# A second set of chunk buffers for the WKV part of a hybrid decoder layer, so that the steps of neighbouring head pairs can be merged

## The chip, the cores and the metric

The kernel runs on the 8 cores of one Trainium2 chip, one program with different data on each core. The metric is the device time in microseconds (us) of the slowest core. The profile is one execution, and it is read on its slowest core. In the trace the engines are PE (TensorE, the matmuls), PEld (its weight loads), DVE (VectorE), ACT (ScalarE), POOL (GpSimd, which here only issues the loads of weights) and SP (SyncE, which issues the other transfers).

## The reference

One decoder layer: two branches, RWKV-7 and RG-LRU, read the same normalized input and are merged by gates. There are 4 prompts of 2048 tokens and 128 running sequences with one new token each; the model width is 2048, and the RWKV branch has 16 heads of 64.

```python
h = rmsnorm(x, norm_g)
z = h @ w_in                                   # 2048 -> 10368
zs = z_sh + rwkv_mu * (z_prev - z_sh)          # token shift
r, k, v = zs[..., :C], zs[..., C:2*C], zs[..., 2*C:3*C]
w = -softplus(-(w_decay0 + tanh(zw) @ w_decay_up)) - 0.5
decay = exp(-exp(w));  a = sigmoid(w_iclr0 + za @ w_iclr_up)
kk = normalized(k * k_k);  k = k * (1 + (a - 1) * k_a)
# per token and head:  y_t = S_t r_t
S_t = S_(t-1) diag(decay_t) + (S_(t-1) (-kk_t)) (kk_t a_t)^T + v_t k_t^T
y = groupnorm(y) * ln_x_g + ln_x_b + sum(r * k * r_k) * v
y_r = (y * silu(z_rg)) @ w_out_rwkv
y_g = (rg_lru(conv(z_lx)) * silu(z_lg)) @ w_out_lru
merged = sigmoid(m_r) * y_r + sigmoid(m_g) * y_g
y = rmsnorm(x + merged @ w_out, final_norm_g)
```

Outputs are y for the prompts and samples, and the last states of the shift, the WKV matrix S, the convolution and the LRU.

## The kernel before

Each core has one half (1024 tokens) of one prompt and 16 of the running sequences. It makes four passes over 512 tokens each. Passes 0 and 1 run over the half before its own and only bring up the states (not "full"); passes 2 and 3 run over its own half and give outputs ("full"); pass 3 takes the 16 sample tokens along as columns 512 to 527. A pass is: `stage_x` (load four tiles of x of 128 tokens, normalize each with ScalarE, transpose into hT), one projection for the low-rank parts, the WKV loop over 8 head pairs, 8 LRU blocks, and in full passes 16 merge blocks and `final_stage` (multiply by w_out, add x, normalize, store).

The WKV part of a head pair is cut into generators, whose steps end at a `yield`:

- `part1`: loads three weight blocks and projects r, k, v (`zmm`, 128x512 matmuls into a pair of PSUM banks), the shift, the decay, the normalized kk, and the exponentials of the cumulated decay; all into slots of the work area WA. It has about 30 steps, 44 in pass 3.
- `part2`: first builds the chunk operands from these slots (ARz, KBz, KB3), then transposes them (TOK), forms the 64x64 products inside a chunk (MSK, MSB), and inverts a triangular 64x64 matrix for each of 8 chunks and 2 heads in 5 levels of squaring (XA, YA, XBt, YBt) with updates of the inverse Q (QA, QB) between them. A level is 16 or 32 matmuls of 64x64 and copies by VectorE and ScalarE from PSUM, and the next level needs these copies.
- `chain`: the recurrence over 8 chunks; each is 3 steps (4 in full passes): products with the state, a copy to WS by ScalarE, the product with the inverse and a copy to US by VectorE, the new state Hf by VectorE and Hball by ScalarE, and in full passes the output y in bank 4 (`BY`).
- `post`: only in full passes: group norm of y, the gate's projection, and in pass 3 the state update of the samples (five broadcast steps with f32 matmuls).

```python
def interleave(a, b, ra=1, rb=1):
    alive = [[g, r] for (g, r) in ((a, ra), (b, rb)) if g is not None]
    while alive:
        for item in list(alive):
            g, r = item
            try:
                for _ in range(r):
                    next(g)
```

`interleave` takes a few steps of each generator in turn, and so sets the order in which the instructions are written. Each engine runs its instructions in this order. `Prog.add` records for each instruction the names (tokens) of the buffers that it reads and writes, and puts in a wait on a semaphore wherever another engine's last use of a token has to come first. All instructions are emitted by one line, L150, so the trace is read by tiles and times, not by lines. PSUM's 8 banks are handed out in rotation: zpair (0,1) and (2,3) for projections, nbr 5, 6, 7 for most others, nbr2 4 to 7 for the levels of part2. The work area WA has 24 slots (W0 to W23) of 528 columns, f32. XT are two buffers of one x tile each. WB are four buffers for weight blocks, which `zblock` loads on POOL's queue.

Of the kernel before, what the change touches and what calls it, by code (L numbers as in the profile page):

```python
# [163 lines left out]
def build(passes):  # L164
# [426 lines left out]
    def part2(hp, ps):  # L591
        samples, full = ps["samples"], ps["full"]
        EX, tEX = CL, tCL
        for h2_ in range(2):
            r_ = rows[h2_]
            add("dve", I("tensor_tensor", out=ARz[h2_][r_, :, 0:64], in0=c3(AV)[r_], in1=c3(EX)[r_], op=ALU.mult),
                reads=[tAV, tEX, "AR3"], writes=["AR3"])
            add("dve", I("tensor_tensor", out=ARz[h2_][r_, :, 64:128], in0=c3(Rt)[r_], in1=c3(EP)[r_], op=ALU.mult),
                reads=[tR, tEP, "AR3"], writes=["AR3"])
            yield  # L600
# [598 lines left out]
```

How the kernel before makes its waits and increments, by code:

```python
    def emit(self):  # L76
# [41 lines left out]
        sig = {}  # L118
        ecount = {e: 0 for e in self.eng}
        esem = {e: [] for e in self.eng}
        dsem = {}
        nwait = 0
        for i, op in enumerate(ops):
            E = op["eng"]
            h = self.eng[E]
            for d in waits[i]:
                sm, val = sig[d]
                h.wait_ge(sm, val)
                nwait += 1
            inst = op["fn"](h) if op["fn"] is not None else None
            if op["dma"] is not None:
                key = op["dma"]
                if key not in dsem:
                    dsem[key] = self._sem("d_" + str(key))
                inst.then_inc(dsem[key], 16)
                sig[i] = (dsem[key], 16 * op["dn"])
            elif need_sig[i]:
                c = ecount[E]
                ep = c // EPOCH
                while len(esem[E]) <= ep:
                    esem[E].append(self._sem("e_%s_%d" % (E, len(esem[E]))))
                inst.then_inc(esem[E][ep], 1)
                ecount[E] = c + 1
                sig[i] = (esem[E][ep], c % EPOCH + 1)
        self.stats = dict(nops=len(ops), nwait=nwait, nsem=self.nsem, sigs=dict(ecount))
```

## Time and profile before

| what | value |
|---|---|
| median of two timed runs | 4748.26 us (4739.81 and 4756.71) |
| the profiled execution's own time | 4748.45 us |
| its span on the slowest core (core 5) | 4747.2 us |
| spans of the 8 cores | 4725.9 to 4747.2 us |
| busy: TensorE, VectorE, ScalarE, GpSimd | 2808.0, 1782.1, 1498.1, 363.1 us |
| mean granted TensorE clock by core | 0.67 to 0.68 |

Busy times are sums over the span, so no engine is busy throughout. The clock is in parts of full speed: 0.50 and 1.00 are its two levels, and a mean between them is a mixture over the stretch. The profiled execution agrees with the median of the runs.

### The profile page before, as it was taken

The numbers are of one execution on the slowest core, as the hardware profiler recorded it, in microseconds if no ns is written. First come the engines' busy times: TensorE is split into PE (matmuls) and PEld (weight loads), VectorE is DVE, ScalarE is ACT, GpSimd is POOL, SyncE is SP. The second block draws the span as 40 slices with busy tenths as digits, with TensorE's granted clock in tenths as the row PEclk, the third lists the DMA queues.
The fourth block names the chain that finished last, engine by engine and source line by source line (L and its number), as shares of the span: only waits on it lengthen the run. The fifth ranks groups of instructions, "written<-read, shape, count | busy, mean of one in ns | idle before, by whom it ended". The sixth has DMA issues, their size and how long they took to land.

```text
span 4747.2 us, 60435 instructions; the slowest of 8 cores (4725.9 to 4747.2 us)
## 1 busy us (share of the span) xinstructions
PE 2808.0 (59%) x21743; PEld 1629.9 (34%) x21743; DVE 1782.1 (38%) x3279; ACT 1498.1 (32%) x2872; POOL 363.1 (8%) x354
## 2 busy tenths in 40 slices
PE   3655554365565435665665697356656666555984
PEld 1434332143433213433333235233332333322453
DVE  3444343343434334433343311234443444433123
ACT  3333334433333343333334400232222232244101
POOL 1000000000000000000000122000000000001320
PEclk8565656656565666666666789666666666577997
DMA  6121212412121231222123899622111222036994
GB/s 98 14 27 14 27 14 23 66 14 27 14 27 14 23 49 17 20 27 24 19 19 33 95 117 131 113 30 27 19 23 23 23 23 27 14 41 81 119 126 70
DMA packets 645535, 203.23 MB, mean 43 GB/s; under 512 B 640421, under 2 KB 640606, under 8 KB 640782
## 3 DMA queue, kind: packets, MB, share of 16 engines
q0 software_dynamic: 605472, 153.64, 34.6%
q1 hardware_dynamic: 39774, 45.75, 3.1%
q8 instruction: 181, 2.97, 0.3%
q14 instruction: 108, 0.88, 0.1%
HBM read 339.63 MB, written 13.47 MB: 74 GB/s over the span
## 4 chain that ended last, share of the span: by engine, by line
PE 39%; DVE 25%; ACT 16%; issue 10%; DMA 7%; DVEq 1%; ACTq 0%; SPq 0%; POOL 0%; POOLq 0%
PE pb L150 39%; DVE s_WA L150 10%; ACT s_WA L150 8%; DMA s_WB<-w_in 4%; ACT L150 3%; DVE s_QA L150 2%; DVE s_QB L150 2%; DVE s_ARz L150 1%; DVE s_Hf L150 1%; DVE s_MSK L150 1%; ACT s_ARENA L150 1%; DVE s_KB L150 1%; ACT s_TOK L150 1%; DVE s_YA L150 1%; DVEq L128 1%
## 5 line engine op out<-in xcount | busy, mean ns | idle before, releaser
L150 PE MATMUL pb<-s_hT,s_WB 128*128 128x512 bf16 (+1 forms) x4944 | 1078.5, 368 | 45.2 <-DMA s_WB<-w_in 39.1
L150 PEld LDWEIGHTS pb<-s_hT,s_WB 128*128 128x128 bf16 x4944 | 412.9, 106 | 559.4 <-issue 304.0
L150 POOL DMA_DIRECT2D s_WB<-w_in x228 | 261.3, 1146 | 4081.5 <-PE pb L150 4081.3
L150 PE MATMUL pb<-s_WA,s_onesblk 128*128 128x512 f32 (+1 forms) x384 | 307.4, 936 | 282.1 <-DVE s_WA L150 186.7
L150 ACT ACT_TABLE_LOAD x200 | 256.6, 1283 | 136.0 <-DVE s_WA L150 83.2
L150 DVE TENSOR_TENSOR s_WA<-pb,s_WA 128x128 f32<-128x128 f32 (+2 forms) x264 | 103.9, 394 | 514.7 <-ACT s_WA L150 345.7
L150 DVE CAST s_US<-pb 64x128 bf16<-64x128 f32 x256 | 71.9, 281 | 487.0 <-PE pb L150 487.0
L150 PEld LDWEIGHTS pb<-s_WA,s_onesblk 128*128 128x128 f32 x384 | 102.8, 304 | 414.6 <-issue 414.5
L150 DVE SCALAR_TENSOR_TENSOR s_WA<-s_WA,s_pvec 128x511 f32<-128x511 f32 (+1 forms) x212 | 159.1, 750 | 187.0 <-ACT s_WA L150 175.7
L150 ACT CAST s_Hball<-s_Hf 128x64 bf16<-128x64 f32 x288 | 70.4, 245 | 498.8 <-DVE s_Hf L150 498.3
L150 ACT ACTIVATE s_WA<-pb 128x512 f32<-128x512 f32 (+1 forms) x168 | 77.2, 459 | 442.2 <-PE pb L150 436.7
L150 ACT ACTIVATE s_WA<-s_WA 128x512 f32<-128x512 f32 (+1 forms) x256 | 158.3, 630 | 130.1 <-DVE s_WA L150 124.7
L150 ACT CAST s_WS<-pb 64x128 bf16<-64x128 f32 x256 | 65.0, 254 | 405.9 <-PE pb L150 405.9
L150 PE MATMUL pb<-s_XCB,s_GXW 128*128 128x512 bf16 (+1 forms) x40 | 18.8, 511 | 292.7 <-ACT s_XCB L150 292.7
L150 DVE TENSOR_TENSOR s_WA<-s_WA 128x512 f32<-128x512 f32 (+2 forms) x184 | 123.4, 670 | 167.0 <-ACT s_WA L150 162.5
L150 PE MATMUL pb<-s_Hball,s_ARz 128*64 128x64 bf16 x512 | 124.8, 244 | 93.7 <-ACT s_Hball L150 93.7
L150 PE MATMUL pb<-s_ARz,s_KBz 128*64 128x128 bf16 x1024 | 126.7, 285 | 89.0 <-DVE s_MSK L150 50.6
L150 DVE SCALAR_TENSOR_TENSOR s_Hf<-pb,s_DLt,s_HDL 128x64 f32<-128x64 f32 x256 | 72.5, 283 | 282.5 <-PE pb L150 212.5
L150 ACT CAST s_YA<-pb 64x512 bf16<-64x512 f32 x96 | 55.7, 580 | 374.0 <-PE pb L150 374.0
L150 PE MATMUL pb<-s_WS,s_QB 64*64 64x64 bf16 x512 | 69.3, 224 | 164.8 <-ACT s_WS L150 123.5
L150 PE MATMUL pb<-s_WB,s_ARENA 128*128 128x128 bf16 (+1 forms) x2304 | 141.3, 225 | 32.0 <-DVE s_WA L150 20.2
L150 PE MATMUL pb<-s_TOK,s_MSK 64*64 64x64 bf16 x512 | 122.9, 240 | 58.3 <-ACT s_WA L150 29.0
(184 smaller groups left out, 5096.6 us busy)
## 6 DMA issues: line engine op xcount, KB each, us to landing
s_WB<-w_in POOLq DMA_DIRECT2D x228, 512.0 KB, 7.3
s_WB<-wout POOLq DMA_DIRECT2D x32, 512.0 KB, 10.1
s_XT<-xprev SPq DMA_DIRECT2D x8, 1024.0 KB, 6.3
s_XT<-xown SPq DMA_DIRECT2D x8, 1024.0 KB, 5.2
s_WB<-worw POOLq DMA_DIRECT2D x32, 256.0 KB, 7.7
s_WB<-wolru POOLq DMA_DIRECT2D x32, 256.0 KB, 7.6
s_WA<-xown SPq DMA_DIRECT2D x8, 1024.0 KB, 9.9
yp<-s_XT SPq DMA_DIRECT2D x8, 1024.0 KB, 4.0
```

What stands on the lines that cost most here:

```text
L128: h.wait_ge(sm, val)
L150: return lambda e: getattr(e, method)(*args, **kw)
```

## The change

The loop is written anew. What `part2` builds from the work area is split off as `part2_build`. The loop runs one head pair further ahead: while the chain of pair hp runs, part2 works on hp+1 and part1 on hp+2, and post on hp-1. For that, ARz, TOK, MSK, MSB, the inverse (TTb, a new copy) and DLt exist twice, by parity of hp. Post's projection now goes to banks 5 to 7 in one step, and in full passes part2's levels rotate over banks 5, 6, 7 rather than 4 to 7, since bank 4 holds the chain's y at the same time.

Space in SBUF is made for this: WA has 22 slots rather than 24; the two x buffers XT lie inside WA (W0 to W3 and W3 to W7); `final_stage` holds three tiles at a time rather than five, and therefore runs over all of w_out for the first three tiles and again for the rest. The lines of the diff that matter:

```diff
-    XT = [sb("XT%d" % i, [128, D], F32) for i in range(2)]
-    NW = 24
+    NW = 22
+    XT = [WA[:, 0:D], WA[:, D:2 * D]]
+    xtt = [wtoks(0, D), wtoks(D, 2 * D)]
-    ARz = [sb("ARz%d" % i, [128, NCH, 128], BF16) for i in range(2)]
+    ARzP = [[sb("ARz%d_%d" % (p_, i), [128, NCH, 128], BF16) for i in range(2)] for p_ in range(2)]
+    TOKP = [sb("TOK_%d" % p_, [64, 3, NCH, 128], BF16) for p_ in range(2)]
+    MSKP = [sb("MSK_%d" % p_, [64, 16, 128], BF16) for p_ in range(2)]
+    MSBP = [sb("MSB_%d" % p_, [64, 16, 128], BF16) for p_ in range(2)]
+    TTbP = [sb("TTb_%d" % p_, [64, 16, 64], BF16) for p_ in range(2)]
...
         for (tt, m) in tiles:
             bx = tt % 2
-                add("sp", I("dma_start", out=XT[bx][:], in_=src[row0 + tt * 128:row0 + (tt + 1) * 128, :]),
-                    writes=["XT%d" % bx], dma="XT%d" % bx)
+                add("sp", I("dma_start", out=XT[bx][:, :], in_=src[row0 + tt * 128:row0 + (tt + 1) * 128, :]),
+                    writes=xtt[bx], dma="XT%d" % bx)
...
+        nbq = nbr if full else nbr2
...
-                bQ = nbr2.next()
+                bQ = nbq.next()
...
-        TTref[0], TTref[1] = Q, Qt
+        add("act", I("copy", out=TTbP[par][:], in_=Q[:]), reads=[Qt], writes=["TTp%d" % par])
+        yield
...
-        pair = zpair.next()
-        yield from zmm_g(slot_rg, pair, samples, hT, "hT")
+        pair = pairr.next()
+        for _ in zmm_g(slot_rg, pair, samples, hT, "hT"):
+            pass
...
+        FG, fgt = WA[:, 4 * D:5 * D], wtoks(4 * D, 5 * D)
+        YB, ybt = WA[:, 3 * D:4 * D], wtoks(3 * D, 4 * D)
+        add("sp", I("dma_start", out=FG[:, :], in_=fng_d.partition_broadcast(128)), writes=fgt, dma="FG")
+        for grp in (tiles_all[0:3], tiles_all[3:]):
+            for i_, (t, m) in enumerate(grp):
+                OUTB[t] = WA[:, i_ * D:(i_ + 1) * D]
...
         run_g(part1(0, ps))
+        part2_build(0, ps)
         run_g(part2(0, ps))
+        run_g(part1(1, ps))
         for hp in range(8):
-            interleave(chain(hp, ps), part1(hp + 1, ps) if hp < 7 else None, 1, 2)
-            interleave(post(hp, ps), part2(hp + 1, ps) if hp < 7 else None)
+            if hp + 1 < 8:
+                part2_build(hp + 1, ps)
+            interleave((chain(hp, ps), 1),
+                       (part2(hp + 1, ps) if hp + 1 < 8 else None, 2),
+                       (part1(hp + 2, ps) if hp + 2 < 8 else None, 2),
+                       (post(hp - 1, ps) if hp >= 1 else None, 1))
+            if full:
+                add("act", I("copy", out=YT[:, 0:PT], in_=pb[BY][:, 0:PT]), reads=[pbt(BY)], writes=[tYT])
+        run_g(post(7, ps))
```

Before, in TensorE's queue in pass 0, the end of the first level of part2 and the start of the second:

```order
L150 MATMUL pb<-s_XA,s_YA 64x64
L150 MATMUL pb<-s_YA,s_XA 64x64
L150 MATMUL pb<-s_QA,s_YA 64x64 x16
L150 MATMUL pb<-s_XBt,s_YBt 64x64
L150 MATMUL pb<-s_YBt,s_XBt 64x64
```

The same place of the changed kernel; s_hT and s_WB are the projection of part1, s_MSK, s_TOK, s_Hball and s_ARz the start of a chunk of the chain:

```order
L150 MATMUL pb<-s_YA,s_XA 64x64
L150 MATMUL pb<-s_QA,s_YA 64x64 x16
L150 MATMUL pb<-s_hT,s_WB 128x512 x4
L150 MATMUL pb<-s_TOK,s_MSK 64x64
L150 MATMUL pb<-s_Hball,s_ARz_0 64x64
L150 MATMUL pb<-s_TOK,s_MSK 64x64
L150 MATMUL pb<-s_Hball,s_ARz_1 64x64
L150 MATMUL pb<-s_XBt,s_YBt 64x64
```

Between the update of Q and the next level there now stand 4 matmuls of the projection and a step of the chain. Before, in SP's queue, the stores and loads around the end of pass 2 (s_WA<-xown are the x tiles of the final stage, yp the outputs, s_XT<-xown the x tiles of pass 3; in brackets the semaphores waited for):

```order
L150 DMA s_WA<-xown 128x2048 [waits e_dve_0,e_act_0]
L150 DMA s_WA<-xown 128x2048 [waits e_dve_0,d_OUTB0]
L150 DMA s_WA<-xown 128x2048 [waits e_act_0,e_dve_0,d_OUTB1]
L150 DMA s_WA<-xown 128x2048 [waits e_dve_0,e_act_0,d_OUTB2]
L150 DMA s_XT<-fng 128x2048
L150 DMA yp<-s_XT 128x2048 [waits e_dve_0] x4
L150 DMA s_XT<-xown 128x2048 [waits d_o_yp]
L150 DMA s_XT<-xown 128x2048
L150 DMA s_XT<-xown 128x2048 [waits d_XT0,e_act_0]
```

The same place of the changed kernel:

```order
L150 DMA s_WA<-fng 128x2048 [waits e_act_0,e_dve_0]
L150 DMA s_WA<-xown 128x2048
L150 DMA s_WA<-xown 128x2048 [waits d_OUTB0]
L150 DMA s_WA<-xown 128x2048 [waits d_OUTB1]
L150 DMA yp<-s_WA 128x2048 [waits e_dve_0] x3
L150 DMA s_WA<-xown 128x2048
L150 DMA yp<-s_WA 128x2048 [waits e_dve_0]
L150 DMA s_WA<-xown 128x2048
L150 DMA s_WA<-xown 128x2048 [waits d_XT0,e_act_0]
L150 DMA s_WA<-xown 128x2048 [waits d_XT1,e_act_0]
```

The fourth x tile of the final stage now stands behind the stores of the first three, and each x tile of pass 3 after the first waits for ScalarE (e_act_0), where before the first two were loaded without it.

## Rows read from the trace of the kernel before

**Rows 1.** The page: part 1, busy time by engine, and part 4, the chain.
```profile
PE 2808.0 (59%) x21743; PEld 1629.9 (34%) x21743; DVE 1782.1 (38%) x3279; ACT 1498.1 (32%) x2872; POOL 363.1 (8%) x354
...
PE 39%; DVE 25%; ACT 16%; issue 10%; DMA 7%; DVEq 1%; ACTq 0%; SPq 0%; POOL 0%; POOLq 0%
```

**Rows 2.** Timeline of POOL, weight loads in passes 0, 2, 3: start, length.
```profile
152.52 1.14 POOL L150 DMA_DIRECT2D s_WB<-w_in  x1 [61.04 <-PE pb L150]
...
647.06 1.14 POOL L150 DMA_DIRECT2D s_WB<-w_in  x1 [71.59 <-PE pb L150]
...
1927.68 1.15 POOL L150 DMA_DIRECT2D s_WB<-w_in  x1 [32.13 <-PE pb L150]
...
2422.29 1.14 POOL L150 DMA_DIRECT2D s_WB<-w_in  x1 [31.59 <-PE pb L150]
...
3281.70 1.14 POOL L150 DMA_DIRECT2D s_WB<-w_in  x1 [99.33 <-PE pb L150]
...
4103.29 1.14 POOL L150 DMA_DIRECT2D s_WB<-w_in  x1 [101.55 <-PE pb L150]
```

**Rows 3.** Windows, pass 0: part2, projections, tail, chain alone, part1 alone, last chain.
```profile
core 5: us, PE busy (x) PEld busy (x) DVE busy (x) ACT busy (x) POOL busy (x), PEclk, DMA share, GB/s
275.40:307.50 32.10, 20.82 (x280) 18.63 (x281) 18.01 (x28) 9.98 (x15) 0.00 (x0) 0.50 0.01 2
307.50:325.20 17.70, 17.69 (x96) 7.63 (x96) 4.82 (x12) 4.79 (x16) 2.29 (x2) 0.82 0.49 47
325.20:343.40 18.20, 4.97 (x25) 2.14 (x24) 5.86 (x12) 9.90 (x18) 1.14 (x1) 0.66 0.44 42
343.40:352.80 9.40, 3.79 (x29) 2.46 (x29) 2.13 (x7) 2.78 (x10) 0.00 (x0) 0.50 0.00 0
81.90:106.80 24.90, 10.11 (x40) 3.86 (x37) 7.47 (x12) 13.49 (x23) 3.43 (x3) 0.70 0.91 84
717.00:747.20 30.20, 12.91 (x114) 8.82 (x115) 7.90 (x22) 6.04 (x26) 0.00 (x0) 0.50 0.00 1
```

**Rows 4.** Timeline of TensorE, chain alone; in brackets the idle time before.
```profile
343.80 0.23 PE L150 MATMUL pb<-s_Hball,s_ARz 128*64 128x64 bf16 x1 [3.01 <-ACT s_Hball L150]
...
344.94 0.28 PE L150 MATMUL pb<-s_WS,s_QB 64*64 64x64 bf16 x2 [0.53 <-ACT s_WS L150]
...
347.01 0.23 PE L150 MATMUL pb<-s_Hball,s_ARz 128*64 128x64 bf16 x1 [0.94 <-ACT s_Hball L150]
```

**Rows 5.** Groups of instructions by form on ScalarE: busy, mean ns, idle before.
```profile
L150 ACT COPY s_TOK<-pb 64x1024 bf16<-64x1024 bf16 x96 | 92.1, 1004 | 108.5 <-PE pb L150 108.1
```

**Rows 6.** Windows: chain alone, post with part2 (pass 2); one period (pass 3).
```profile
1961.40:1976.30 14.90, 7.32 (x57) 4.99 (x57) 2.27 (x8) 3.03 (x13) 0.00 (x0) 0.50 0.00 0
1976.80:2014.70 37.90, 27.04 (x292) 18.13 (x291) 24.21 (x38) 16.64 (x26) 1.14 (x1) 0.64 0.16 15
3290.00:3427.00 137.00, 89.38 (x607) 48.48 (x606) 60.19 (x99) 38.28 (x89) 4.56 (x4) 0.61 0.20 24
```

**Rows 7.** Timeline of ScalarE and of SP's queue around stage_x, passes 1 and 3.
```profile
884.56 1.91 ACT L150 ACTIVATE s_ARENA<-s_XT 128x2048 bf16<-128x2048 f32 x1
...
887.47 2.00 ACT L150 ACTIVATE s_ARENA<-s_XT,s_rstd 128x2048 bf16<-128x2048 f32 x1 [0.36 <-DVE s_rstd L150]
...
3031.46 15.98 SPq L150 DMA_DIRECT2D s_XT<-xown  x4
...
3037.05 1.91 ACT L150 ACTIVATE s_ARENA<-s_XT 128x2048 bf16<-128x2048 f32 x1 [12.97 <-DMA s_XT<-xown]
```

**Rows 8.** Windows: final stage's blocks and tail, pass 2.
```profile
2933.00:2988.00 55.00, 50.67 (x876) 50.24 (x873) 15.98 (x55) 0.00 (x0) 15.99 (x14) 0.97 1.30 119
2988.00:3031.00 43.00, 1.44 (x26) 1.26 (x23) 11.31 (x15) 10.10 (x13) 1.14 (x1) 0.56 0.61 133
```

**Rows 9.** Timeline of ScalarE, the final stage's tail in pass 2.
```profile
3002.38 1.91 ACT L150 ACTIVATE s_XT<-s_WA 128x2048 f32<-128x2048 f32 x1 [10.40 <-DMA yp<-s_XT]
...
3012.17 1.91 ACT L150 ACTIVATE s_XT<-s_WA 128x2048 f32<-128x2048 f32 x1 [7.23 <-DMA yp<-s_XT]
```

More of the change, by code:

```diff
@@ L264, in build @@
     YBt = sb("YBt", [64, 16, 64], BF16)
+    Y1 = YBt
     QA = sb("QA", [64, 16, 64], BF16)
@@ L351, in build @@
     for i_ in range(2):
-        add("dve", I("memset", ARz[i_][:], 0.0), writes=["AR3"])
+        for p_ in range(2):
+            add("dve", I("memset", ARzP[p_][i_][:], 0.0), writes=["AR3p%d" % p_])
         add("dve", I("memset", KBz[i_][:], 0.0), writes=["KBz"])
@@ L589, in c3, with part2_build @@
         return t[:, 0:PT].rearrange("p (c l) -> p c l", l=64)
-    def part2(hp, ps):
+    def part2_build(hp, ps):
         samples, full = ps["samples"], ps["full"]
+        par = hp % 2
+        ARz, tAR = ARzP[par], "AR3p%d" % par
+        DLt, tDL = DLtP[par], "DLt%d" % par
         EX, tEX = CL, tCL
[L594 to L600, printed above, removed]
         add("dve", I("tensor_tensor", out=KB3[:, :, 0:64], in0=c3(KM), in1=c3(EM), op=ALU.mult),
@@ L617, in part2 @@
                 reads=[tLOGD, tSMP], writes=[tSMP])
-        yield
+    def part2(hp, ps):
+        samples, full = ps["samples"], ps["full"]
+        par = hp % 2
+        ARz, tAR = ARzP[par], "AR3p%d" % par
+        TOK, MSK, MSB = TOKP[par], MSKP[par], MSBP[par]
+        tTOK = ["TOK%dp%d" % (i_, par) for i_ in range(3)]
+        tMSK, tMSB = "MSKp%d" % par, "MSBp%d" % par
+        nbq = nbr if full else nbr2
         for i3 in range(3):
@@ L688, in part2 @@
             for g in range(2):
-                bX = nbr2.next() if not last else None
-                bY = nbr2.next()
+                bX = nbq.next() if not last else None
+                bY = nbq.next()
                 for q in range(8):
@@ L1003, in final_stage @@
         row0 = ps["row0"]
-        tiles = [(tt, 128) for tt in range(4)] + ([(4, NS)] if samples else [])
-        def otoks(t):
-            return [wt[i] for i in range((t * D) // NCOLMAX, ((t + 1) * D - 1) // NCOLMAX + 1)]
-        OUTB = [WA[:, t * D:(t + 1) * D] for t in range(5)]
-        for (t, m) in tiles:
-            if t < 4:
-                add("sp", I("dma_start", out=OUTB[t][:, :], in_=src[row0 + t * 128:row0 + (t + 1) * 128, :]),
-                    writes=otoks(t), dma="OUTB%d" % t)
-            else:
-                add("sp", I("dma_start", out=OUTB[t][0:NS, :], in_=xs_d[:, :]), writes=otoks(t),
-                    dma="OUTB%d" % t)
@@ L1016, in final_stage @@
-        FG = XT[1]
-        add("sp", I("dma_start", out=FG[:], in_=fng_d.partition_broadcast(128)), writes=["XT1"], dma="XT1")
-        for cb in range(16):
-            slot = zblock(cb * 128, samples, wsrc=wout_d)
-            for (t, m) in tiles:
-                b = nbr.next()
-                c0 = t * 128
-                for j in range(16):
-                    add("pe", I("matmul", pb[b][0:m, 0:128], lhsT=MT[:, j, c0:c0 + m], rhs=WB[slot][:, j, :],
-                                start=(j == 0), stop=(j == 15)), reads=["ARENA1", "WB%d" % slot],
-                        writes=[pbt(b)])
-                add("dve", I("tensor_tensor", out=OUTB[t][0:m, cb * 128:(cb + 1) * 128], in0=pb[b][0:m, 0:128],
-                             in1=OUTB[t][0:m, cb * 128:(cb + 1) * 128], op=ALU.add),
-                    reads=[pbt(b)] + otoks(t), writes=otoks(t))
```

182 lines of the change are left out of this document (105 added, 77 removed).

## Prediction

> **What bounds the kernel now.** I read the page first: TensorE is busy for 59% of the span, and of the chain that ended last it holds 39%, VectorE 25% and ScalarE 16% [rows 1]. No engine is full, so the time lies in hand-overs between engines, and the question is in which stage. The starts of the weight loads give the beat of the WKV loop: (647.06 - 152.52) / 6 = 82.4 us for one head pair in pass 0, (2422.29 - 1927.68) / 5 = 98.9 in pass 2 and (4103.29 - 3281.70) / 6 = 136.9 in pass 3 [rows 2]. Seven such periods in each pass make about 575, 575, 690 and 960 us, some 2800 of the 4747: the change works on the right part. Next I cut one period of pass 0 into its stages [rows 3]. The build takes 4.6 us (from the end of the chain to the first part2 matmul, VectorE alone). Part2 takes 32.1 us with TensorE busy for 20.8, at a granted clock of 0.50. Chain with part1's projections takes 17.7 us with TensorE full, clock 0.82. Part1's tail with the chain takes 18.2 us with TensorE busy for only 5.0, and the last three chunks of the chain, alone, 9.4 us with 3.8 busy. These chunks follow each other every 3.2 us (343.80, 347.01) and each is matmul, copy, matmul, copy, TensorE standing 0.5 to 3.0 us before a piece [rows 4]. TensorE is thus idle for 35 of 82 us while another head pair's work could run.
>
> **Passes 0 and 1, the loop.** The changed loop merges chain (1 step a round), part2 of the next pair (2 steps) and part1 of the one after (2 steps). Chain has 24 steps, part2 20, part1 about 30. So rounds 1 to 10 hold all of part2, part1's projections and 10 chain steps; rounds 11 to 15 part1's tail and 5 chain steps; the last 9 chain steps, three chunks, stay alone as now. My sum for a period: build 4.6, as now, since it stands ahead of the merged part; rounds 1 to 10; tail 18.2, as now; chain alone 9.4. For rounds 1 to 10 TensorE's own work is the bound: 20.8 + 17.7 [rows 3] and 10 chain steps at 3.8 / 9 = 0.42 us, 4.2, together 42.7 if the clock stays as it was stage by stage. If part2's half-clock work ran at full clock it would shrink by up to 10, to 32. I take 39, nearer to the upper end, because every part2 level still ends in a copy before the next can start. The period is then 4.6 + 39 + 18.2 + 9.4 = 71 us, with bounds 64 and 76 from the clock alone and 82 if nothing is hidden.
> A pass now takes 7 x 82.4 + 30.2 (the last chain alone, [rows 3]) = 607 us for the loop. After: part1 of pair 1 stands alone ahead of the loop, 24.9 us by part1 of pair 0 [rows 3], which is a loss since chain of pair 0 hid it; six full periods, 426; one in which chain 6 meets only part2 of pair 7, 4.6 + 32.1 + 4 for the chain's steps between, and 14 chain steps left at 1.06, 56 in all; and chain 7, 30.2. That is 537, a gain of 70 in each pass, **140** for two. The 32 added copies of the inverse (64x1024; the nearest row is the 1.0 us of ScalarE's copies of that shape, [rows 5]) lie inside the rounds: ScalarE is busy for 10.0 of 32.1 us of part2 [rows 3]. Without that cover they would cost 32.
>
> **Pass 2.** Post of the pair before now joins the rounds too. Today post and part2 together take 37.9 us with TensorE busy for 27.0, against 36.7 for build and part2 in pass 0, and the chain alone takes 14.9 [rows 3, 6]. In the rounds: 27.0 + 17.7 + 5 for ten chain steps is 50, of which I take 45 with some gain of clock; 4.6 build, 18 tail, and 17 of the 32 chain steps alone at 4.05 us a chunk of four steps, 17. That is 85. Against it stands that part2's levels, which have four PSUM banks in passes 0 and 1, get only banks 5, 6 and 7 here, shared with the chain, the reductions, and post's projection. About 20 bank hand-overs in part2 become waits. A hand-over in the chain leaves TensorE idle for 0.53 to 0.94 us [rows 4]; at 0.5 this is 10 us. I take 95, bounds 85 and 105. The loop is now 7 x 98.9 + 42 = 734 us, after it 28 (part1 of pair 1 alone) + 6 x 95 + 75 (the period without part1, some 20 less) + 42 (chain 7, eight chunks at 4.05, and post 7) = 715: **19** gained (bounds 79 and -41).
>
> **Pass 3.** A period holds 137.0 us with TensorE busy for 89.4 [rows 6], so 47.6 idle, and post's sample steps hold part of it. By the sums above 11 of 35 idle us are recovered in pass 0, and 4 of 35 in pass 2. I take 10 here, a period of 127, bounds 115 and 138. Loop now 7 x 136.9 + 83 = 1041 (chain 7, then post 7 for 50); after 32 (part1, with more steps) + 6 x 127 + 92 (the period without part1) + 75 (chain 7 with post 6) + 50 = 1011: **30** gained (bounds 102 and -36).
>
> **What pays for the buffers: loading x.** The two x buffers now lie in the work area and share one of its slots, W3, so the load of a tile waits until ScalarE has read the tile before, on SP's queue, and no tile can be loaded before the last LRU block or the last store has left the area. Now pass 1 has its tiles ready: a tile takes from 884.56 to 887.47 + 2.00, 4.9 us, and the next starts at once [rows 7]. In pass 3 the first tile shows the load: issue 3031.46, ScalarE starts 3037.05, 5.6 us [rows 7]. Serial, four tiles cost 4 x (5.6 + 4.9) = 42 us against 21, so +21 in passes 1 and 2; +18 in pass 3, where the first load is not hidden today either; about +15 in pass 0. Nothing else can run then, since the transposes need the tiles. Together **+75** (bounds 50 and 90).
>
> **The final stage.** It now runs in two groups of tiles, and reads all of w_out for each, 64 blocks of 512 KB rather than 32. Now a block takes 64 matmuls at 50.67 / 876 = 58 ns, 3.7 us, while 119 GB/s come in [rows 8]. With 48 matmuls a block would need 2.8 us of TensorE, but the load then decides; I take 3.7 for both groups, bounds 2.8 and 4.4 (512 KB at 119 GB/s). Group 1 is then as long as the stage is now (59). Then its three tiles are normalized at 9.8 us each (3002.38 to 3012.17, [rows 9]); the x tile of group 2 is queued behind their three stores on SP: 2 x 9.8 + 5.2 (the third tile up to its store) + 5.6 = 30 us. Until then TensorE can fill three banks and four weight buffers stand loaded, 7 of the 16 blocks; the other 9 take 33, the last tile with its store 10. So 59 + 73 against 59 + 43 (the tail of today, [rows 8]), **+30** in pass 2. In pass 3, where a block has 80 matmuls today, group 1 takes 59 against 75, and two tiles end group 2: 59 + 83 against 75 + 5 x 9.8, **+18**. Sum +48, bounds 20 and 85.
>
> **The sum.** 4748 (the profiled execution took 4748.45, the median of the runs is 4748.26) - 140 - 19 - 30 + 75 + 48 = **4682 us**, 1.4% faster.
>
> **Rival 1, the clock.** In part2 alone, TensorE busy 65%, the granted clock is 0.50; in the projections, TensorE full, 0.82 on average, and in the final stage of pass 2, busy 92%, it is 0.97 [rows 3, 8]. If merged rounds leave it few pauses, it goes to 2.4 GHz there: rounds 1 to 10 take 32 rather than 39, the period 64, twelve periods save 84 more. In passes 2 and 3 some 5 a period might add 60, though the three banks speak against it. I count half: 4682 - 84 - 30 = **4568**. For it: the half-clock level work is the longest stage. Against: each level still waits for two copies.
> The Trainium skill, page "TensorE: Matmul & The Clock Gate", section "Why this matters for your kernels", asks for TensorE to be kept continuously busy so that it gets and keeps the full clock; the row of the final stage agrees, and by that rule the time would be this rival's.
> The same page's section "A second HAM failure mode: psum-queue depth-cycling" tells the opposite of a kernel whose matmuls cycle through PSUM banks with small pauses: the clock swings and throughput falls. Part2's 0.50 at 65% busy fits it, and by it the rounds would stay at 42.7, 12 x 3.7 more, which makes 4726.
>
> **Rival 2, slower: TensorE's queue in order.** The place is rounds 1 to 10. If a part2 step at the queue's head waits for its bank or its copy, the projection and chain matmuls behind it wait too. Fully in series a round would be 2 x 1.7 (32.1 us over 19 steps) + 1.8 + 1.06 = 6.2 us, 62 rather than 39, and the period 94. With the rest as in the sum, a period of 71 + 66 / 12 = 76.5 is where the gain of the loop no longer pays for the 123 us of loads and second pass: a quarter of the way to the serial case. At periods of 77, 100 and 132 us the gains are 68, -11 and 0: 4748 - 57 + 123 = **4814**. At half the way, 82, it would pass 4870. For it: three banks in the full passes, and hand-overs in every level. Against: in pass 2 post already goes beside part2 at almost no cost [rows 3, 6].
>
> **Rival 3, the costs alone are smaller or larger.** If group 2 of the final stage and the x tiles overlap better than worked out (20 and 50), the forecast becomes 4629; at their upper ends (85 and 90) 4734. This is inside the forecast's case.
>
> **Chances.** Forecast case, 4620 to 4740: 0.55. Rival 1: 0.2. Rival 2, with larger stalls in it: 0.25. The range for 8 in 10 cuts off the ends of both rivals: 4560 to 4820. What a measurement here can tell from no change is about 2%, 95 us: 4653 and 4843. Faster by more: rival 1 and about a third of the forecast's case, 0.38. Slower by more: the worse half of rival 2, 0.12. Within: 0.5.
>
> **What the profile after should show.** Weight loads of pass 0 come every 71 us (64: rival 1; 77 or more: rival 2). The rounds show a granted clock over 0.6 and TensorE busy over 75%. In stage_x the four Squares lie some 10.5 us apart, not 5. The w_out loads count 64, and between two groups there is a gap of about 30 us with little TensorE work. TensorE's total of busy time hardly changes; more table loads on ScalarE, or level groups waiting over 1 us each in passes 2 and 3, would prove the sum wrong.

## The result and the profile after

The changed kernel takes 4949.68 us (median of 11 runs, 4942.69 to 4987.3) against 4751.11 us (median of 10 runs): a ratio of 1.0414, 95% interval 1.0385 to 1.0443. It is 4.1% slower, outside the range of the forecast. The profiled execution spans 4965.0 us on its slowest core, 217.8 more than before. This execution took 17 us more than the median run, and its slowest core, 7, belongs to a die whose cores ran at a lower mean clock (0.65, against 0.67 on cores 0 to 3), so that the loop of pass 2, 769 us below, takes 761 on those. Its page, parts 1 and 4:

```profile
PE 2862.9 (58%) x21743; PEld 1628.8 (33%) x21743; DVE 1772.5 (36%) x3281; ACT 1533.8 (31%) x2906; POOL 398.9 (8%) x386
...
PE 40%; DVE 19%; ACT 19%; issue 11%; DMA 10%; DVEq 1%; ACTq 0%; SPq 0%; POOL 0%; POOLq 0%
```

Against [rows 1] the work is nearly the same: TensorE 55 us more, VectorE 10 less, ScalarE 36 more. Of the chain, DMA's share has gone from 7 to 10% and ScalarE's from 16 to 19, and VectorE's has fallen from 25 to 19. So most of the added time is in waits, and the question is again in which stage. ScalarE's timeline has an instruction at each border of a stage. The ends of passes 0 and 2 (the copy of the inverse, then the first copy of the state by the chain; a Square opens a tile in `stage_x` and in the final stage; the tanh is that of the low-rank part; s_XCB belongs to the first LRU block):

```profile
157.27 1.04 ACT L150 COPY s_TTb<-s_QB 64x1024 bf16<-64x1024 bf16 x1 [4.92 <-DVE s_QB L150]
...
189.82 0.24 ACT L150 CAST s_Hball<-s_Hf 128x64 bf16<-128x64 f32 x1
...
1654.57 1.91 ACT L150 ACTIVATE s_ARENA<-s_WA 128x2048 bf16<-128x2048 f32 x1 [6.56 <-DMA s_WA<-xown]
...
1664.44 1.91 ACT L150 ACTIVATE s_ARENA<-s_WA 128x2048 bf16<-128x2048 f32 x1 [4.95 <-DMA s_WA<-xown]
...
1709.82 0.63 ACT L150 ACTIVATE s_LWD<-s_WA 64x512 bf16<-64x512 f32 x1
...
1813.64 0.24 ACT L150 CAST s_Hball<-s_Hf 128x64 bf16<-128x64 f32 x1
...
2582.46 0.62 ACT L150 CAST s_XCB<-s_WA 128x512 bf16<-128x512 f32 x1 [4.30 <-DVE s_WA L150]
...
3004.64 1.91 ACT L150 ACTIVATE s_WA<-s_WA 128x2048 f32<-128x2048 f32 x1 [82.81 <-DVE s_WA L150]
...
3034.17 1.91 ACT L150 ACTIVATE s_WA<-s_WA 128x2048 f32<-128x2048 f32 x1 [8.67 <-DMA yp<-s_WA]
...
3101.59 1.91 ACT L150 ACTIVATE s_WA<-s_WA 128x2048 f32<-128x2048 f32 x1 [64.86 <-DVE s_WA L150]
...
3116.29 1.91 ACT L150 ACTIVATE s_ARENA<-s_WA 128x2048 bf16<-128x2048 f32 x1 [12.14 <-DMA s_WA<-xown]
```

The tiles of `stage_x` lie 9.9 us apart and wait for their load, where a tile took 4.9 and the next started at once ([rows 7]). With the same marks in both traces (the last merge block by VectorE's last write to the merged tile) the stages are, in us, before and after:

| stage | pass 0 | pass 1 | pass 2 | pass 3 |
|---|---|---|---|---|
| first Square to tanh | 48.6, 56.3 | 42.2, 57.6 | 43.0, 55.2 | 47.9, 64.6 |
| tanh to first chain (part1, build and part2 of pair 0; after: part1 and build of pair 1 too) | 57.8, 90.7 | 57.4, 89.5 | 60.6, 103.8 | 65.2, 113.1 |
| first chain to first LRU block (the loop) | 616.4, 527.6 | 615.6, 533.8 | 749.5, 768.8 | 1046.5, 1050.9 |
| LRU, and merge blocks in full passes | 121.1, 128.3 | 120.7, 127.9 | 344.3, 340.3 | 380.2, 385.1 |
| last merge to the next pass or the end | | | 125.5, 193.6 | 170.3, 235.0 |

Passes 0 and 1 are shorter by 41 and 27 us from first Square to first Square; passes 2 and 3 are longer by 139 each. In full passes the loop gives nothing back for the longer start, and the final stage costs 68 and 65 us. The beat of the loop, from the weight loads on POOL after, as [rows 2]:

```profile
201.66 1.14 POOL L150 DMA_DIRECT2D s_WB<-w_in  x1 [30.98 <-PE pb L150]
...
566.95 1.14 POOL L150 DMA_DIRECT2D s_WB<-w_in  x1 [43.35 <-PE pb L150]
...
1921.68 1.14 POOL L150 DMA_DIRECT2D s_WB<-w_in  x1 [54.93 <-PE pb L150]
...
2344.55 1.14 POOL L150 DMA_DIRECT2D s_WB<-w_in  x1 [54.97 <-PE pb L150]
...
3431.84 1.14 POOL L150 DMA_DIRECT2D s_WB<-w_in  x1 [74.93 <-PE pb L150]
...
3998.46 1.14 POOL L150 DMA_DIRECT2D s_WB<-w_in  x1 [71.57 <-PE pb L150]
```

(566.95 - 201.66) / 5 = 73.1 us in pass 0 (82.4 before), (2344.55 - 1921.68) / 4 = 105.7 in pass 2 (98.9), (3998.46 - 3431.84) / 4 = 141.7 in pass 3 (136.9). The period fell where the levels have four banks and rose where they have three; that the banks are the cause is tested below. In pass 2, TensorE's groups of the levels over three periods (2026.59 to 2344.55); the idle time ahead of them stands behind the last bar:

```profile
L150 PE MATMUL pb<-s_QA,s_YA 64*64 64x64 bf16 x144 | 10.0, 232 | 7.4 <-DVE s_XBt L150 7.4
L150 PE MATMUL pb<-s_YA,s_XA 64*64 64x64 bf16 x96 | 9.7, 215 | 6.5 <-ACT s_XBt L150 6.5
...
L150 PE MATMUL pb<-s_QB,s_YBt 64*64 64x64 bf16 x96 | 7.2, 237 | 3.3 <-DVE s_XA L150 3.3
...
L150 PE MATMUL pb<-s_YBt,s_MSB 64*64 64x64 bf16 x48 | 4.8, 214 | 3.9 <-ACT s_XA L150 3.8
```

A product of YA and XA doesn't read XBt: by the kernel's tokens, what ties it to the copy to XBt is the bank which that copy empties and the product is to fill. All eight groups of the levels together stand idle 35.8 us, 11.9 a period. The final stage of pass 2 on TensorE:

```profile
3049.35 5.09 PE L150 MATMUL pb<-s_WB,s_ARENA 128*128 128x128 bf16 x64 [31.81 <-DVE s_WA L150]
3062.76 1.86 PE L150 MATMUL pb<-s_WB,s_ARENA 128*128 128x128 bf16 x16 [8.32 <-DMA s_WB<-wout]
3065.67 1.87 PE L150 MATMUL pb<-s_WB,s_ARENA 128*128 128x128 bf16 x16 [1.04 <-DMA s_WB<-wout]
...
3099.24 1.86 PE L150 MATMUL pb<-s_WB,s_ARENA 128*128 128x128 bf16 x16 [6.77 <-DMA s_WB<-wout]
```

Between the groups of tiles TensorE stands for 31.8 us, then four blocks run at once (the loaded buffers), and nine more come at the pace of their loads: (3099.24 - 3062.76) / 8 = 4.6 us a block.

### The profile page after: what moved, and what is told of

Read it like the earlier page. It is cut to its first block, busy times and chain, and to the rows that moved or that the text cites. A ratio compares the mean times of both kernels' runs of the same rounds, so it can differ in the third digit from the quotient of the medians.

```text
span 4965.0 us, 60068 instructions; the slowest of 8 cores (4918.9 to 4965.0 us)
## 1 busy us (share of the span) xinstructions
PE 2862.9 (58%) x21743; PEld 1628.8 (33%) x21743; DVE 1772.5 (36%) x3281; ACT 1533.8 (31%) x2906; POOL 398.9 (8%) x386
## 4 chain that ended last, share of the span: by engine, by line
PE 40%; DVE 19%; ACT 19%; issue 11%; DMA 10%; DVEq 1%; ACTq 0%; SPq 0%; POOL 0%; POOLq 0%
PE pb L150 40%; DVE s_WA L150 10%; ACT s_WA L150 7%; ACT L150 4%; DMA s_WB<-wout 3%; DMA s_WB<-w_in 2%; DMA s_WA<-xown 2%; DVE s_Hf L150 1%; ACT s_ARENA L150 1%; ACT s_KBz L150 1%; DVE s_YBt L150 1%; DMA s_WA<-xprev 1%; DVE s_QB L150 1%; ACT s_Hball L150 1%; DVE s_US L150 1%
## 5 line engine op out<-in xcount | busy, mean ns | idle before, releaser
L150 PE MATMUL pb<-s_hT,s_WB 128*128 128x512 bf16 (+1 forms) x4944 | 1161.4, 392 | 25.1 <-DMA s_WB<-w_in 15.4
L150 PEld LDWEIGHTS pb<-s_hT,s_WB 128*128 128x128 bf16 x4944 | 440.4, 110 | 620.1 <-issue 459.8
L150 PE MATMUL pb<-s_WA,s_onesblk 128*128 128x512 f32 (+1 forms) x384 | 291.8, 894 | 232.3 <-DVE s_WA L150 135.4
L150 ACT ACTIVATE s_WA<-s_WA 128x512 f32<-128x512 f32 (+2 forms) x265 | 175.3, 673 | 496.3 <-DVE s_WA L150 444.2
L150 DVE TENSOR_TENSOR s_WA<-pb,s_WA 128x128 f32<-128x128 f32 (+1 forms) x240 | 91.4, 382 | 602.7 <-ACT s_WA L150 344.3
L150 PE MATMUL pb<-s_WB,s_ARENA 128*128 128x128 bf16 (+1 forms) x2304 | 167.2, 242 | 197.0 <-DVE s_WA L150 107.8
L150 PEld LDWEIGHTS pb<-s_WB,s_ARENA 128*128 128x128 bf16 (+1 forms) x2304 | 155.9, 108 | 208.6 <-issue 207.0
L150 ACT COPY s_WA<-pb 128x512 f32<-128x512 f32 (+1 forms) x181 | 91.1, 508 | 262.5 <-PE pb L150 261.4
L150 PE MATMUL pb<-s_WS,s_TTb 64*64 64x64 bf16 x512 | 73.1, 233 | 149.8 <-ACT s_WS L150 115.0
L150 PEld LDWEIGHTS pb<-s_Hball,s_ARz 128*64 128x64 bf16 x512 | 63.2, 123 | 282.9 <-issue 258.7
## 6 DMA issues: line engine op xcount, KB each, us to landing
s_WB<-wout POOLq DMA_DIRECT2D x64, 512.0 KB, 12.9
```

The source lines that it names most:

```text
L150: return lambda e: getattr(e, method)(*args, **kw)
```

## The experiments

Each was timed beside the kernel before; ratios are to it. The table gives the two stages of the WKV part by the marks above, tanh to first chain and loop, for the runs that bear on them, on the slowest core of each:

| run | pass 0 | pass 1 | pass 2 | pass 3 | ratio |
|---|---|---|---|---|---|
| before | 57.8, 616.4 | 57.4, 615.6 | 60.6, 749.5 | 65.2, 1046.5 | 1 |
| after | 90.7, 527.6 | 89.5, 533.8 | 103.8, 768.8 | 113.1, 1050.9 | 1.0414 |
| e3 | 90.7, 527.6 | 89.5, 529.5 | 62.7, 788.8 | 67.4, 1057.9 | 1.0329 |
| e4 | 89.8, 530.1 | 89.5, 529.5 | 96.0, 680.8 | 111.3, 1045.6 | 1.0255 |
| e5 | 96.1, 584.8 | 95.6, 577.4 | 103.4, 757.9 | 113.0, 1050.1 | 1.0662 |
| e9 | 90.7, 527.6 | 91.3, 534.1 | 62.7, 791.0 | 67.4, 1102.9 | 1.0423 |
| e11 | 89.4, 526.4 | 93.6, 531.7 | 62.7, 761.2 | 67.5, 1061.2 | 1.0302 |
| e8 | 89.4, 530.0 | 91.0, 529.5 | 96.0, 684.4 | 112.4, 1043.4 | 0.9800 |
| e7 | 89.4, 530.9 | 90.5, 524.4 | 96.5, 684.4 | 67.7, 1096.2 | 0.9826 |
| e10 | 89.4, 526.3 | 91.1, 524.7 | 96.5, 684.6 | 113.0, 994.5 | 0.9696 |
| e12 | 76.7, 528.7 | 76.0, 532.6 | 83.2, 680.6 | 102.6, 1049.5 | 0.9715 |
| e13 | 74.6, 500.3 | 78.9, 516.0 | 83.9, 685.6 | 96.4, 998.7 | 0.9476 |

**e1, x buffers in slots of their own.**

```diff
-    XT = [WA[:, 0:D], WA[:, D:2 * D]]
-    xtt = [wtoks(0, D), wtoks(D, 2 * D)]
+    XO = [11 * NCOLMAX, 15 * NCOLMAX]
+    XT = [WA[:, o:o + D] for o in XO]
+    xtt = [wtoks(o, o + D) for o in XO]
```

> The changed kernel with one edit: the two x buffers lie in slots W11 to W14 and W15 to W18 of the work area, so that they share no slot and lie outside what the LRU blocks use. Theory A (loading x in series, without a load ahead, costs 20 us a pass): the four Squares of passes 0, 1, 2 come 5 us apart again instead of 10, and the time falls by 55 to 75 us, from 1.041 of the kernel before to about 1.027. Rival (the loads are not what the passes wait for, the transposes or the weight loads would end as late): under 20 us.

Measured: 1.0293 (1.0264 to 1.0322), 1.2 points or 57 us less than the changed kernel. ScalarE's timeline in pass 1 of this run, second and third tile:

```profile
829.59 1.91 ACT L150 ACTIVATE s_ARENA<-s_WA 128x2048 bf16<-128x2048 f32 x1
...
835.33 1.91 ACT L150 ACTIVATE s_ARENA<-s_WA 128x2048 bf16<-128x2048 f32 x1 [0.83 <-DMA s_WA<-xprev]
```

They are 5.7 us apart again. Theory A holds: by the marks all of the 75 us of loading x are gone. They don't all reach the total, because in this execution the last merge to the next pass took 208.8 and 250.3 us, 15 more than in the changed kernel. Part of the new slots is that of the final stage's buffers, but this explains little: from the last tile's Square to the next pass's first it is 16.6 us rather than 14.7. Runs that change neither the slots nor the final stage (e3, e4, e9, e11) took 207 to 218 and 245 to 251 there, so the stage varies by this much from run to run; why is not shown.

**e2, the final stage in one go.**

```diff
...
-        for grp in (tiles_all[0:3], tiles_all[3:]):
+        H32 = hT[:].rearrange("p a b -> p (a b)").bitcast(F32)
+        FG, fgt = H32[:, 0:D], ["hT"]
+        YB, ybt = H32[:, D:2 * D], ["hT"]
+        for grp in (tiles_all,):
```

> The changed kernel with the final stage over all tiles at once, w_out read once, its output tile and the norm weights in the buffer of hT. Theory A (the second reading of w_out and the late x tile cost 65 us in each full pass): the time falls by 110 to 135 us, to about 1.015 of the kernel before. Rival (the full passes lose their time in the WKV loop, and the final stage costs the 48 us that the prediction gave it): 40 to 60 us, to about 1.030.

Measured: 1.0138 (1.011 to 1.0167), 2.8 points or 131 us less. The last merge to the next pass takes 125.9 and 172.0 us, nearly as in the kernel before (125.5 and 170.3). Theory A holds. TensorE's timeline in pass 2 of this run shows the blocks without the gap of 31.8 us:

```profile
2944.63 19.92 PE L150 MATMUL pb<-s_WB,s_ARENA 128*128 128x128 bf16 x304 [8.64 <-DVE s_WA L150]
...
2967.60 19.63 PE L150 MATMUL pb<-s_WB,s_ARENA 128*128 128x128 bf16 x320 [3.05 <-DMA s_WB<-wout]
```

**e3, the full passes in the old order.**

```diff
-        nbq = nbr if full else nbr2
+        nbq = nbr2
...
+        if full:
+            for hp in range(8):
+                interleave((chain(hp, ps), 1), (part1(hp + 1, ps) if hp < 7 else None, 2))
+                add("act", I("copy", out=YT[:, 0:PT], in_=pb[BY][:, 0:PT]), reads=[pbt(BY)], writes=[tYT])
+                if hp < 7:
+                    part2_build(hp + 1, ps)
+                interleave((post(hp, ps), 1), (part2(hp + 1, ps) if hp < 7 else None, 1))
```

> The changed kernel, but in the two full passes with the order of the kernel before (chain with part1, then post with part2, levels on four banks); passes 0 and 1 stay merged, all the double buffers and copies stay. Theory A (in the full passes the merged order itself loses, 62 us in pass 2 and 52 in pass 3 with the lonely part1): periods of 99 and 137 us again, and the time falls by about 110 us, to 1.018. Rival (the copies, the new slots or a lower clock slow the full passes, not the order): periods stay near 105 and 141, and under 30 us are won.

Measured: 1.0329 (1.0306 to 1.0353), 40 us less, between theory and rival. The lonely part1 is gone (62.7 and 67.4), but the loops are longer than before the change, in pass 2 by 39 us and in pass 3 by 11. So something in the new code slows even the old order; e9 and e11 look for it.

**e4, five banks for the levels in pass 2.**

```diff
+    nbr5 = Rot([5, 1, 6, 3, 7])
...
-        nbq = nbr if full else nbr2
+        nbq = nbr if samples else (nbr5 if full else nbr2)
```

> The changed kernel, but in pass 2 part2's levels rotate over five PSUM banks, 5, 1, 6, 3, 7 (1 and 3 are idle there, since only pass 3 has sample columns), rather than three. Theory A (bank hand-overs make the period 106 us): it falls to 93 to 97, the time by 55 to 75 us in all, to about 1.028. Rival (the queue in order: what the levels wait for is their own copies and the work ahead of them): the period stays over 102 us and under 25 us are won.

Measured: 1.0255 (1.0223 to 1.0286), 75 us less, and all of it in pass 2. POOL's weight loads, and the groups of the levels over three periods (1897.68 to 2178.42), of this run:

```profile
1897.68 1.14 POOL L150 DMA_DIRECT2D s_WB<-w_in  x1 [55.90 <-PE pb L150]
...
2269.59 1.14 POOL L150 DMA_DIRECT2D s_WB<-w_in  x1 [54.43 <-PE pb L150]
```

```profile
L150 PE MATMUL pb<-s_YA,s_XA 64*64 64x64 bf16 x96 | 7.9, 200 | 1.5 <-ACT s_WA L150 1.0 <-DVE s_US L150 0.5
...
L150 PE MATMUL pb<-s_QA,s_YA 64*64 64x64 bf16 x144 | 7.3, 197 | 3.7 <-ACT s_XBt L150 1.4 <-DVE s_US L150 0.9 <-DVE s_QA L150 0.7
L150 PE MATMUL pb<-s_QB,s_YBt 64*64 64x64 bf16 x96 | 5.6, 215 | 0.0
...
L150 PE MATMUL pb<-s_YBt,s_MSB 64*64 64x64 bf16 x48 | 4.0, 206 | 0.0
```

The period is (2269.59 - 1897.68) / 4 = 93.0 us, 12.7 less. Nearly all waits of these four groups for a copy that they don't read are gone; the eight groups stand 16.8 us, 5.6 a period. The 6.3 us saved are half of the 12.7. The other half is TensorE's own work, as the windows over the same three periods show, after and in this run (columns as in [rows 3]):

```profile
2026.59:2344.55 317.96, 196.98 (x1495) 111.67 (x1495) 118.68 (x216) 106.35 (x214) 13.70 (x12) 0.60 0.21 21
```

```profile
1897.68:2178.42 280.74, 178.19 (x1496) 101.64 (x1495) 118.39 (x216) 106.49 (x214) 13.69 (x13) 0.66 0.24 23
```

For the same matmuls it is busy 197.0 and 178.2 us, 6.3 a period less, at a mean granted clock of 0.66 rather than 0.60. (On cores 1 to 5 after, the same periods hold 194.2 us at 0.61, so there it is 5.4 a period.) Theory A holds. The Trainium skill, page "TensorE: Matmul & The Clock Gate", section "A second HAM failure mode: psum-queue depth-cycling", tells of a kernel whose small pauses between groups of matmuls, as it cycles through PSUM banks, make the clock swing and cost throughput; these rows agree as far as means between the two levels can show it.

**e5, three banks in passes 0 and 1 too.** The edit is `nbq = nbr` in all passes.

> The changed kernel with part2's levels on three banks (5, 6, 7) rather than four in passes 0 and 1 as well; nothing else is changed. Theory A (too few banks is what the merged order pays with, as the run with five banks in pass 2 suggests): the periods of passes 0 and 1 go from 73 to 80 or more us, their loops from 530 to about 590, and the time up by 80 to 140 us, to about 1.065. Rival (pass 2 gained from banks 1 and 3 for some reason of its own, such as its chain's y in bank 4): within 20 us of the changed kernel.

Measured: 1.0662 (1.0603 to 1.0721), 118 us more. POOL's loads in pass 0 of this run:

```profile
290.93 1.15 POOL L150 DMA_DIRECT2D s_WB<-w_in  x1 [42.62 <-PE pb L150]
...
617.97 1.14 POOL L150 DMA_DIRECT2D s_WB<-w_in  x1 [42.46 <-PE pb L150]
```

The period is 327.04 / 4 = 81.8 us, nearly that before the change. One bank less takes the gain of the merged order away. Theory A holds, with a bank taken away as with banks added.

**e9 and e11, what slows the old order.** e9 is e3 with `part2_build` cut into steps and interleaved with post; e11 is e9 with post's projection as before:

```diff
-        pair = pairr.next()
-        for _ in zmm_g(slot_rg, pair, samples, hT, "hT"):
-            pass
+        pair = zpair.next()
+        yield from zmm_g(slot_rg, pair, samples, hT, "hT")
```

> As the run with the full passes in the old order, but with the build of the chunk operands again interleaved with post, as in the kernel before, rather than standing alone ahead of post. Theory A (the 39 us by which pass 2's loop was longer there than in the kernel before are 7 lonely builds of 4.6 us and 8 copies of the inverse of 1.0): the loop of pass 2 goes from 789 back to 750 to 760 and the time to about 1.020. Rival (the double buffers or new slots cost something in the old order as well): it stays over 780.

> As the run with the full passes in the old order and the build interleaved with post, and the projection of post again in banks 0 to 3, four matmuls a step, as in the kernel before. Theory A (what made the old order slower there than in the kernel before is that post's projection is issued in one piece and no longer fills part2's pauses): pass 2's loop goes from 791 to 750 to 765 us, pass 3's from 1103 to 1050 to 1070, the time to about 1.022. Rival (the copies of the inverse or the order of the build): pass 2's loop stays over 780.

Measured: e9 1.0423 (1.0375 to 1.0471), a miss: the loop of pass 2 stays at 791.0, and that of pass 3 is 45 us longer than in e3, which no run here explains. e11 1.0302 (1.0286 to 1.0317): the loops fall to 761.2 and 1061.2, as expected, though the whole stays above the expected 1.022. So in the old order post's projection as the change has it costs 30 us a pass or more. The edit changes two things, one piece or steps and banks 5 to 7 or 0 to 3; which of them costs the time was not taken apart. The other 12 to 15 us over the kernel before are near the eight copies of the inverse (8.3 by 1.04 us each) and were not taken apart either.

**e8 and e7, the three edits together.** e8 is e1, e2 and e4 at once; e7 is that with pass 3 in the old order.

> The changed kernel with three of the edits at once: x buffers in slots of their own, the final stage in one go, five banks in pass 2. Theory A (three separate costs, which add): 1.041 - 0.012 - 0.028 - 0.016 = 0.986 of the kernel before, faster by 1.4%. Rival (they hide one another, x loads behind the final stage above all): over 0.995.

> The three edits at once, and pass 3 in the order of the kernel before (chain with part1, then post with build and part2 on four banks). Theory A (in pass 3, where no idle bank is left, the merged order costs the 48 us of the lonely part1 and gains nothing in its periods): 45 us less than with the three edits, about 0.976. Rival (pass 3's merged order is not what it loses by): within 10 us of the three edits.

Measured: e8 0.9800 (0.9738 to 0.9862), against 0.986 expected: the costs add. In e8 the last merge to the next pass takes 117.6 and 172.1 us, so nothing of e1's longer final stage is left. e7 0.9826 (0.9762 to 0.9889), a miss: the old order saves 45 us ahead of the loop and loses 53 in it, with post's projection in one piece and in banks 5 to 7, as in e9.

**e10, five banks in pass 3.** It is e8 with this edit (lines against the changed kernel):

```diff
+    nbr3s = Rot([5, 2, 6, 3, 7])
+    zpair1 = Rot([(0, 1)])
...
-            pair = zpair.next()
+            pair = (zpair1 if samples else zpair).next()
...
-        nbq = nbr if full else nbr2
+        nbq = nbr3s if samples else (nbr5 if full else nbr2)
```

> The three edits, and in pass 3 five banks for part2's levels (5, 2, 6, 3, 7), won by giving part1's three projections one pair of banks (0 and 1) rather than two in turn. Theory A (the bank shortage is what the merged order loses by in pass 3 too): the loop of pass 3 goes from 1043 us to 960 to 1000, and the time from 0.980 of the kernel before to about 0.967. Rival (pass 3 is bound by the sample steps of post, which the merge only moves): the loop stays over 1025 us.

Measured: 0.9696 (0.9679 to 0.9713); pass 3's loop is 994.5 us, 49 less than in e8. Theory A holds: the bank shortage was what the merged loop lost by in pass 3 as well. The 113.0 us ahead of the loop stay.

**e12 and e13.** e12 is e8 with `interleave((part2(0, ps), 1), (part1(1, ps), 2))` ahead of the loop; e13 is e10 and e12 with six banks (4, 1, 5, 3, 6, 7) for the levels in passes 0 and 1.

> The three edits, and part1 of pair 1 merged with part2 of pair 0 ahead of the loop, rather than alone behind it. Theory A (the lonely part1 costs 33 to 45 us a pass, nothing hides it): the stretch from the low-rank projection to the first chain falls from 90 to about 65 us in passes 0 and 1 and by 25 or more in passes 2 and 3, the time to about 0.960. Rival (part2 and part1 side by side only slow each other): under 10 us a pass.

> The last two edits together, and six banks (4, 1, 5, 3, 6, 7) rather than four for the levels in passes 0 and 1. Theory A (each level group waits for a bank, so more banks still help): the loops of passes 0 and 1 fall from 530 to about 500 us, and the time goes to 0.935 to 0.95. Rival (four banks are enough, since a level has two groups of two banks): those loops stay within 8 us of 530, and the time is 0.945 to 0.96.

Measured: e12 0.9715 (0.9699 to 0.973): 10 to 15 us a pass, between theory (25) and rival (under 10). e13 0.9476 (0.9458 to 0.9495), 4512 us: faster than both kernels by 5.2 and 9.0%. With six banks the loops of passes 0 and 1 took 500.3 and 516.0 us on the slowest core; on cores 0 to 3 of the same execution they took 497 to 500 and 503 to 504, against 526 to 528 and 524 to 527 on those cores in e8. So Theory A holds; the total alone, which lies in both ranges, would not tell it from its rival.

## Why the prediction was wrong, step by step

The forecast was 283 us short, and no error made up for another: 34 us lie in the loops of passes 0 and 1, 82 in pass 2, 82 in pass 3 and 85 in the final stage. The step that failed is the merged rounds of the full passes, counted as TensorE's own work without idle time, and in pass 3 without the three banks; the second group of the final stage was sized too short beside it.

| term of the sum | predicted | measured (spans of the profiled runs) |
|---|---|---|
| loading x | +75 | +75: pass 0 starts 8.3 later, LRU to next pass 7.2 and 7.2, Square to tanh 7.7, 15.4, 12.2, 16.7 |
| loops of passes 0 and 1, with the lonely part1 | -140 | -106: 32.9 - 88.8 and 32.1 - 81.8 |
| pass 2, the same | -19 | +63: 43.2 + 19.3 |
| pass 3, the same | -30 | +52: 47.9 + 4.4 |
| final stage | +48 | +133: 68.1 + 64.7 |
| sum | -66 | +217, and 1 in LRU and merge |

- **What bounds it, and the merged rounds of passes 0 and 1.** Right in mechanism; the loops gave 106 of the 140 us. The period is 73.1 us for 71, within the bounds (whose upper end, 76, should be 74.9 by its own parts: 4.6 + 42.7 + 18.2 + 9.4). The rounds of one period, from the first matmul of part2 to the copy of its inverse, in pass 0 and in pass 2 of the changed kernel (columns as in [rows 3]):

```profile
262.42:305.08 42.66, 34.84 (x378) 21.53 (x379) 23.51 (x42) 14.89 (x32) 3.43 (x3) 0.78 0.36 31
2119.33:2184.47 65.14, 49.05 (x401) 27.98 (x401) 26.72 (x47) 19.59 (x37) 4.56 (x4) 0.66 0.18 18
```

  The first took 42.7 us where I had 39, with TensorE busy for 82% at a clock of 0.78, as the signs asked. My 42.7 for its work at the old clocks counts the chain steps twice: the 17.7 us of [rows 3] hold 32 matmuls of the chain already, and the 376 of the two rows, 38.5 us, are as many as the rounds contain. So 39 left hardly any idle time, and TensorE stood 7.8 us beside 34.8 of work. The lonely part1 was sized 24.9 and cost 32 to 33: the copy of the inverse, ending at 158.3, stands ahead of it, and the chain starts only at 189.8, after the build of the next pair. That the seven copies in the loop hide inside the rounds was not tested by itself.
- **Loading x.** Right, in mechanism and size, and pass by pass; e1 by itself takes 57 us off the total.
- **Pass 2.** This step failed. The price of three banks, 10 us a period, was near (12.7 by e4, half of it as a lower clock), but it stood on a base that was too small: 85 us, where e4 with five banks measured 93.0. I had taken the rounds at 45: TensorE's own work of 50, of which 5 for chain steps are counted twice as above, with some gain of clock, and nothing for the time that it stands in them. The rounds of one period of e4:

```profile
2071.22:2124.99 53.77, 44.22 (x404) 25.76 (x405) 26.64 (x47) 19.68 (x37) 4.56 (x4) 0.75 0.21 21
```

  The work alone, 44.2 us, was what I took for the rounds; but they took 53.8, since TensorE stood 9.5 us even with five banks. With three (above) they took 65.1, with 49.1 busy and 16.1 idle. The rest of the period, 39 us (93.0 less 53.8), was near the sum's 39.6. At 105.7 the six periods cost 64 us more than the 95 of the sum; another 15 are the part1 of pair 1 ahead of the loop, 43 us rather than 28, of which e4 gives back 8 (96.0 rather than 103.8), so the three banks cost there too.
- **Pass 3.** The same step, with no bank term at all in the working: I took a share of the idle time as recovered, 127 us, and measured 141.7. With five banks (e10) the loop is 49 us shorter and the period 134.2. The three banks were in the text of pass 2 only. Part1 of pair 1 cost 48 us rather than 32.
- **Final stage.** The mechanism was right, its sizes were not. From the first Square of group 1 to the next pass it is 111.7 us rather than 73. The x tile's load is issued 35.3 us after that Square rather than 25 (ScalarE's second Square, and the issue in SP's queue):

```profile
3022.94 1.91 ACT L150 ACTIVATE s_WA<-s_WA 128x2048 f32<-128x2048 f32 x1 [14.46 <-DMA yp<-s_WA]
...
3039.91 0.42 SPq L150 DMA_DIRECT2D s_WA<-xown  x1
```

  I took 9.8 us a tile from the second and third tile of [rows 9], but the first two were 14.2 apart already in the kernel before:

```profile
2988.14 1.91 ACT L150 ACTIVATE s_XT<-s_WA 128x2048 f32<-128x2048 f32 x1 [77.47 <-DVE s_WA L150]
```

  Now they are 18.3 and 11.2 apart (3004.64, 3022.94, 3034.17), and the first store takes 11.6 us from issue to landing rather than 7.5, probably because of the w_out loads beside it. The load lands after 8.7 us, not 5.6. The four loaded blocks, 5.1 us, wait for it too and were not in the sum. The nine late blocks took 46.7 us (from 3054.4, when TensorE finished the loaded ones, to 3101.1) rather than 33: a first wait of 8.3, then 4.6 a block. I took 3.7 from a stretch in which the loads were ahead most of the time; my upper bound of 4.4 was nearer. The last tile with its store and the next load took 14.7 us rather than 10.
- **The rivals.** Rival 2 named the mechanism that came true, the queue waiting for its bank in the full passes, but priced it at 4814, with periods of 77, 100 and 132 where 73, 106 and 142 were measured. The chance of slower was put at 0.12. Rival 1, the clock, came in part, though the mean over the loop of pass 0 hides it (0.65 from 273.20 to 566.95). In the rounds above it was 0.78, where part2 alone had 0.50 and the projections 0.82 [rows 3], and TensorE's work was 34.8 us rather than 38.5 at the old clocks. But with the 7.8 us that it stood, the rounds took 42.7 and not the rival's 32.
- **What was not in the working.** Post's projection in one piece and in banks 5 to 7. e11 shows what it costs in the old order, 30 us or more a pass; in the merged order it was not tried alone.

## What to carry to other kernels

When steps are merged to fill an engine's pauses, count the buffers on the way out of it, here PSUM banks, before counting the idle time: with 3, 4 and 6 banks for the levels the same merged loop of pass 0 takes 585, 528 and 500 us (e5, after, e13). And count the time for which an engine stands in the merged stretch, not its work alone. Space that is taken for the second set of buffers has a price of its own in stages that the change doesn't speak of; price each of them from the transfers that it puts in series, and look first for space that lies idle at that time, as hT in the final stage. And try the parts of such a change apart: with its payments mended and banks found, the change made the kernel 5.2% faster (e13); as it stood it was 4.1% slower.

## What the runs showed of the hardware that was not expected

The granted clock was higher where TensorE paused less. The same matmuls in pass 2, with 6.3 us less idle a period ahead of the levels, were granted 0.66 rather than 0.60 and were done in 59.4 rather than 65.7 us, so that here a wait removed was worth twice its length. The rounds of pass 0 show it again: with four banks the row above has 42.7 us, TensorE busy for 34.8, clock 0.78; one period with three banks (e5) and one with six (e13) are

```profile
280.17:331.87 51.70, 38.40 (x379) 23.20 (x379) 23.61 (x43) 14.85 (x32) 3.43 (x3) 0.73 0.23 23
```

```profile
292.54:332.24 39.70, 32.33 (x377) 20.04 (x377) 23.37 (x42) 14.64 (x32) 3.42 (x3) 0.83 0.31 31
```

A load of 512 KB of w_out took a median of 12.9 us from issue to landing with 64 such loads (10.1 with 32 before); over all runs it was 12.9 to 15.0 with 64 and 8.5 to 12.6 with 32. In the last nine blocks of pass 2 the pace was 4.6 us a block, while the window shows a DMA share of 1.21 and 133 GB/s:

```profile
3040.00:3102.00 62.00, 21.88 (x208) 19.59 (x208) 4.66 (x16) 0.41 (x1) 14.06 (x13) 0.56 1.21 133
```
